# Softmax division moved behind the value products, first scores moved into the projection stage, and GpSimd's table building moved behind the attention heads

### What does this kernel compute?

```python
def sink_attend(scores, valid, sink, v, eq):
    scores = jnp.where(valid, scores, -jnp.inf)
    sink_col = jnp.broadcast_to(sink.astype(F32).reshape(N_KV_HEADS, GQA_GROUP, 1, 1), scores.shape[:-1] + (1,))
    probs = jax.nn.softmax(jnp.concatenate([scores, sink_col], axis=-1), axis=-1)[..., :-1]
    return jnp.einsum(eq, probs.astype(v.dtype), v)
...
for i in range(DEPTH):
    h = rmsnorm(x, norm_mix[i])
    if i % N_MIXERS == 0:
        o, nk, nv = swa_prompt(h, w_qkv[j], w_o[j], q_norm[j], k_norm[j], sinks[j])   # 16 heads of 64, window 128
    else:
        o, sr, si = s5_mixer(h, st_re[j], st_im[j], ...)                              # complex diagonal scan, GLU
    x = x + o
    o, cb = conv_ffn(rmsnorm(x, norm_ffn[i]), st_conv[i], w_up[i], conv_w[i], conv_b[i], w_down[i])
    x = x + o
```

### Which lines change?

The probabilities are no longer divided. The reciprocals of a pair's sums are spread over the 64 rows of each head by eight products against the identity, copied from PSUM by ScalarE, and multiplied into the value products by VectorE, which then makes the high and low parts. The sink's exponential is taken once per pair. The first two pairs' scores and masks, and the exponentials of the first two heads, go among qkv units 8 to 11, with PSUM banks of their own. Query statistics go to GpSimd (`pow`) instead of a square root on ScalarE and a reciprocal on VectorE. The decode tokens' scores, turns and outputs use free columns beside the heads' turned tiles. GpSimd starts its tables once the attention's results are stored, with two buffers, and makes the last table for all groups at once. In the state-space stage the skip tables are made a stage earlier, one scaled tile goes ahead of the second response copy, and GpSimd scales two tiles (3 and 4) instead of four (4 to 7).

```diff
             def attn_exp(a):
+                act.wait_ge(sem("maxed"), a // 2 + 1)
+                low, s = soft_of(a)
+                for blk in range(NB):
+                    v = probs_of(a)[:, blk * 256 + lowest(blk):blk * 256 + 256]
+                    ins = act.activation(v, v, ACT.Exp, bias=low[:, blk:blk + 1], scale=-1.0, accum_out=s[:, blk:blk + 1])
+                if a % 2:
+                    r = pair_soft(a // 2)[2]
+                    ins = act.activation(r, r, ACT.Exp)
+                ins.then_inc(sem("exp_done"), 1)
...
-                    elif u == 9:
-                        query_sd(0)
+                    elif u >= 10:
+                        attn_exp(u - 10)
...
-            def attn_out(j):
-                act.wait_ge(sem("pv_done"), j + 1)
-                act.activation(tiles(op_hi, j)[:, 0:SEQ], ps[:, out_bank(j), :], ACT.Copy).then_inc(sem("o_hi"), 1)
+            def recips_out(j):
+                act.wait_ge(sem("r_turned"), j + 1)
+                if j:
+                    act.wait_ge(sem("o_done"), j)
+                act.activation(recips[:], ps[:, 7, :], ACT.Copy).then_inc(sem("r_out"), 1)
...
             for j in range(NPR):
+                attn_turn(2 * j, {1: s_pT[:], 3: s_pT[:], 4: s_st[:, 0:64]}.get(j))
+                if j == 0:
+                    sample_scores()
+                recips_out(j)
                 if j + 1 < NPR:
                     attn_exp(2 * j + 2)
                 attn_turn(2 * j + 1)
...
-                after(dve.reciprocal(r, s))
-                for blk in range(NB):
-                    v = probs[a % 6][:, blk * 256 + lowest(blk):blk * 256 + 256]
-                    ins = ts(v, v, r[:, blk:blk + 1], None, ALU.mult)
-                ins.then_inc(sem("p_done"), 1)
+                dve.reciprocal(r, s).then_inc(sem("recip"), 1)
...
+            def attn_out(j, part):
+                o = heads_out[:]
+                if part == 0:
+                    dve.wait_ge(sem("pv_done"), j + 1)
+                    dve.wait_ge(sem("r_out"), j + 1)
...
+                    tt(o, ps[:, 6, :], recips[:], ALU.mult).then_inc(sem("o_done"), 1)
+                    dve.wait_ge(sem("o_done"), j + 1)
+                    dve.tensor_copy(tiles(op_hi, j)[:, 0:SEQ], o).then_inc(sem("o_hi"), 1)
+                else:
+                    dve.wait_ge(sem("o_hi"), j + 1)
+                    tt(tiles(op_lo, j)[:, 0:SEQ], o, tiles(op_hi, j)[:, 0:SEQ].bitcast(F32),
+                       ALU.subtract).then_inc(op_ready, 1)
...
+                if u >= 8:
+                    scores((u - 8) // 2, u % 2)
...
+            def reciprocals(j):
+                pe.wait_ge(sem("recip"), j + 1)
+                if j == 0:
+                    pe.wait_ge(sem("s_st_done"), 1)
+                else:
+                    pe.wait_ge(sem("r_out"), j)
+                r = pair_soft(j)[2]
+                for blk in range(NB):
+                    for e in range(2):
+                        c = 4 * e + blk
+                        ins = pe.matmul(ps[64 * e:64 * e + 64, 7, blk * P:(blk + 1) * P],
+                                        r[:, c:c + 1].to_broadcast([P, HD]), ident[:], start=True, stop=True)
+                ins.then_inc(sem("r_turned"), 1)
...
+            turn(0)
+            sample_scores()
+            query_stat(7)
+            sample_stat()
             for j in range(NPR):
-                turn(2 * j)
+                if j:
+                    turn(2 * j)
+                reciprocals(j)
                 if j + 2 < NPR:
                     scores(j + 2, 0)
...
+            pool.wait_ge(sem("attn_stored"), 1)
             for j in range(NJ):
-                if j >= 1:
-                    pool.wait_ge(sem("g_out"), 16 * j)
-                seed(bb, CH - 1, j)
+                if j >= 2:
+                    pool.wait_ge(sem(f"g_out{j % 2}"), 16 * (j // 2))
+                t = recd[j % 2]
+                seed(t, bb, CH - 1, j)
...
-            for k in range(KT // 2, KT):
+            for k in (3, 4):
                 v = u3[:, CH * k:CH * (k + 1), :]
...
                 if n == 2:
+                    act.wait_ge(sem("e_out"), 32)
...
+                if j == 3:
+                    dve.wait_ge(sem("u_in"), 16 * SPG * KT)
+                    dve.wait_ge(sem("u_in_late"), 16 * (CH + 2 - SPG) * KT)
+                    scale_u(0)
                 if j == 4:
                     responses_out(0)
...
                 if j == 0:
                     scale_u(2)
-                    skip(1)
                     responses_out(1)
...
-                    scale_u(3)
+                elif j < 4:
+                    scale_u(j + 4)
```

More of the change, by code:

```diff
@@ L119, in trunk_program @@
         new_rows, _ = place("new_rows", 512, at=D0 + 8 * KT * TOK + 8192)
-        probs = [place(f"probs{b}", NB * 256, at=HX + 4096 * b)[0] for b in range(6)]
+        TMP = D0 + 8 * KT * TOK
+        early = (D0 + 16640, D0 + 20736, D0 + 8192, D0 + 12288)
+        probs = [place(f"probs{a}", NB * 256, at=early[a] if a < 4 else HX + 4096 * (a % 6))[0] for a in range(10)]
         probsT = [place(f"probsT{b}", 7 * P, at=HX + 24576 + 3584 * b)[0] for b in range(2)]
-        mask, _ = place("mask", 256, at=HX + 31744)
+        mask, _ = place("mask", 256, at=D1 + 37248)
         ksT, _ = place("ksT", NS * 2 * P, at=D0 + 25088)
[L124 to L129, removed]
+        heads_out, _ = place("heads_out", SEQ, at=TMP)
+        recips, _ = place("recips", SEQ, at=TMP + 2048)
+        s_st, _ = place("s_st", P, at=TMP + 4096)
+        s_pr, _ = place("s_pr", P, at=TMP + 4608)
+        s_pT, _ = place("s_pT", P, at=TMP + 5120)
+        qn_sq, _ = place("qn_sq", 8 * NS, at=TMP + 5632)
+        q_st, _ = place("q_st", 65, at=D1 + 38272)
+        q_rs, _ = place("q_rs", 66, at=D1 + 38560)
+        kp = [place("kp0", TOK, at=TMP + 10240)[0]]
         k_rms = [place(f"k_rms{b}", TOK, at=D0 + 16384 + 2080 * b)[0] for b in range(2)]
-        qn_rms, _ = place("qn_rms", 8 * NS, at=D0 + 20544)
         up_row = [place(f"up_row{b}", UCOL, at=D1 + 2112 * b)[0] for b in range(2)]
@@ L192, in trunk_program @@
         NL = 9
-        pw, _ = place("pw", NL * 2 * 2 * GP)
-        ccd, _ = place("ccd", 4 * JQ * 2 * 2 * GC, at=BB)
+        pw, PW = place("pw", NL * 2 * 2 * GP)
+        ccd = [place(f"ccd{h}", 4 * JQ * 2 * 2 * GC, at=(BB, PW)[h])[0] for h in range(2)]
+        recd = [rec, place("rec1", JQ * 2 * P, at=D1 + 12672 + 16384)[0]]
+        e_all, _ = place("e_all", 2 * GP * NC, at=D1 + 12672)
         rsb = [sq[1], sqs]
@@ L282, in soft_of, with pair_soft, probs_of, score_bank @@
         def soft_of(a):
[L284 to L289, removed]
+            e = a % 2
+            low, s, _ = pair_soft(a // 2)
+            return low[:, 4 * e:4 * e + 4], s[:, 4 * e:4 * e + 4]
+        def pair_soft(j):
+            s = soft[:, 24 * (j % 3):24 * (j % 3) + 24]
+            return s[:, 0:8], s[:, 8:16], s[:, 16:24]
+        def probs_of(a):
+            return probs[a] if a < 4 else probs[4 + (a - 4) % 6]
+        def score_bank(j, half, e):
+            return 4 + e if j == 0 or (j == 1 and half == 0) else 2 * e + half
+        def head_bank(a):
+            return 0 if a % 2 and a >= 12 else 4
         def lowest(blk):
@@ L392, in _ @@
             sp.wait_ge(units_done, BASE["dn01"] + 2)
-            sp.wait_ge(sem("g_out"), 16 * NJ)
+            for b in range(2):
+                sp.wait_ge(sem(f"g_out{b}"), 16 * NJ // 2)
             for j in range(NJ):
@@ L491, in _ @@
             pool.dma_start(sink[:], i["sinks"].to_broadcast([P, HEADS])).then_inc(attn_in, 16)
-            for n in range(NS):
-                pool.dma_start(sink_row[n * HEADS:(n + 1) * HEADS, :], i["sink_col"]).then_inc(attn_in, 16)
+            for e in range(2):
+                for t in range(8):
+                    h, r = t // 4 * 8 + e * 4 + t % 4, e * 64 + t * NS
+                    pool.dma_start(sink_row[r:r + NS, :], i["sink_col"][h:h + 1, :].to_broadcast([NS, 1])
+                                   ).then_inc(attn_in, 16)
             for t, name in ((cw, "conv_w"), (cb, "conv_b"), (cbuf, "conv_buf")):
@@ L511, in _, with cmul @@
             pre_rows()
[L512 to L517, removed]
+            def cmul(o_re, o_im, a_re, a_im, b_re, b_im, conj=False, temps=None):
+                if temps is None:
+                    n = a_re.shape[2]
+                    temps = [ptmp[:, h * JQ * 64:h * JQ * 64 + JQ * n].rearrange("p (q n) -> p q n", q=JQ)
+                             for h in range(2)]
+                t0, t1 = temps
                 tt = pool.tensor_tensor
@@ new lines, in query_rstd @@
+            def query_rstd(r, lo, hi):
+                pool.wait_ge(sem("q_copied"), r + 1)
+                if r == 0:
+                    after(pool.memset(q_rs[:, 65:66], -0.5))
+                after(pool.tensor_scalar(q_st[:, lo:hi], q_st[:, lo:hi], EPS, None, ALU.add))
```

(239 more changed lines are left out.)

266 lines of the change are left out of this document (107 added, 159 removed).

### What did one profiled run look like?

One profiled execution on the slowest core, in us unless ns is written; L12 is line 12 of the kernel. 1 busy time (PEld: TensorE's weight loads), 2 busy tenths in 40 slices (PEclk: granted clock), 3 DMA queues, 4 the chain that ended last, 5 costly groups with the idle time before them and its releaser, 6 DMA issues.

```text
span 1171.4 us, 25292 instructions
## 1 busy us (share of the span) xinstructions
PE 1114.0 (95%) x9696; PEld 1090.7 (93%) x9696; DVE 729.4 (62%) x1188; ACT 460.0 (39%) x762; POOL 434.1 (37%) x877
## 2 busy tenths in 40 slices
PE   5999869999999999999997889999999999999998
PEld 5998658999999999999996789999999999999998
DVE  6876984678875337777338844547777533777732
ACT  5423763354443124444433333335444312444310
POOL 6007776778767888830248840000000000000000
PEclk9998989999999999999999899999999999999999
DMA  7422002323353233233757322222223322222322
GB/s 248 137 73 101 37 36 77 133 98 107 128 190 122 99 106 110 99 98 128 265 125 209 114 77 93 95 95 77 90 90 100 116 72 91 90 90 90 117 84 102
DMA packets 47802, 129.06 MB, mean 110 GB/s; under 512 B 12161, under 2 KB 17521, under 8 KB 47745
## 3 DMA queue, kind: packets, MB, share of 16 engines
q1 hardware_dynamic: 42272, 114.68, 29.9%
q0 software_dynamic: 5472, 13.63, 3.4%
HBM read 109.79 MB, written 18.21 MB: 109 GB/s over the span
## 4 chain that ended last, share of the span: by engine, by line
PE 64%; DVE 3%; issue 1%; ACT 1%; DVEq 0%; ACTq 0%
PE ps L1505 20%; PE ps L1507 20%; PE ps L1506 20%; PE ps L1815 1%; PE ps L1827 1%; DVE zst L1454 1%; PE ps L1836 0%; PE ps L1794 0%; PE ps L1751 0%; DVE rstd L1015 0%; DVE vrot L1442 0%; DVE vrot L1439 0%; DVE u_in L1375 0%; PE ps L1765 0%; ACT yc L963 0%
## 5 line engine op out<-in xcount | busy, mean ns | idle before, releaser
L1505 PE MATMUL ps<-hx_hi,w_hi 128*128 128x260 f32 x1600 | 456.7, 285 | 15.9 <-DVE w_lo L996 11.8
L1507 PE MATMUL ps<-hx_hi,w_lo 128*128 128x260 f32 x1600 | 454.1, 284 | 0.0
L1506 PE MATMUL ps<-hx_lo,w_hi 128*128 128x260 f32 x1600 | 452.7, 283 | 0.0
L674 ACT ACTIVATE w_hi<-w_raw 128x1024 fp32r<-128x1024 f32 (+1 forms) x156 | 175.7, 1126 | 453.4 <-PE ps L1507 453.4
L1505 PEld LDWEIGHTS ps<-hx_hi,w_hi 128*128 128x128 f32 x1600 | 303.2, 189 | 18.0 <-DVE w_lo L996 11.7
L1506 PEld LDWEIGHTS ps<-hx_lo,w_hi 128*128 128x128 f32 x1600 | 303.1, 189 | 0.1
L1507 PEld LDWEIGHTS ps<-hx_hi,w_lo 128*128 128x128 f32 x1600 | 303.1, 189 | 0.0
L996 DVE TENSOR_TENSOR w_lo<-w_raw,w_hi 128x1024 fp32r<-128x1024 f32 (+1 forms) x156 | 207.6, 1331 | 99.8 <-ACT w_hi L674 99.8
L1505 PE MATMUL ps<-hid_hi,w_hi 128*128 128x260 f32 x704 | 199.0, 283 | 0.9 <-DVE hid_lo L1326 0.9
L1507 PE MATMUL ps<-hid_hi,w_lo 128*128 128x260 f32 x704 | 198.7, 282 | 0.0
L1506 PE MATMUL ps<-hid_lo,w_hi 128*128 128x260 f32 x704 | 198.7, 282 | 0.0
(11 more groups left out here) (272 smaller groups left out, 1628.1 us busy)
## 6 DMA issues: line engine op xcount, KB each, us to landing
w_raw<-in_wup SPq DMA_DIRECT2D x88, 512.0 KB, 3.2
w_raw<-in_wdn SPq DMA_DIRECT2D x32, 704.0 KB, 4.1
w_raw<-in_wglu SPq DMA_DIRECT2D x16, 512.0 KB, 3.2
w_raw<-in_wqkv SPq DMA_DIRECT2D x12, 512.0 KB, 3.3
w_raw<-in_wo SPq DMA_DIRECT2D x8, 512.0 KB, 3.3
g_scr<-rec POOLq DMA_DIRECT2D x8, 512.0 KB, 3.2
c_scr<-rec POOLq DMA_DIRECT2D x8, 512.0 KB, 3.8
wst<-g_scr SPq DMA_DIRECT2D x8, 512.0 KB, 8.0
```

Of the source, the lines that this page charges most:

```text
L674: act.activation(w_hi[b][:, 0:kt * P], w_raw[b][:, 0:kt * P], ACT.Copy).then_inc(hi_done, 1)
L1505: pe.matmul(out, wh, xh, start=(k == 0), stop=False)
L1506: pe.matmul(out, wh, xl, start=False, stop=False)
L1507: ins = pe.matmul(out, wl, xh, start=False, stop=(k == kt - 1))
```

### How long did it take before?

| what | value |
|---|---|
| median of 3 runs | 1174.71 us (1171.3 to 1176.94) |
| profiled execution, its own time | 1173.18 us |
| its span in the profile | 1171.4 us |
| mean granted TensorE clock | 0.985 |
| busy: TensorE / VectorE / ScalarE / GpSimd | 95% / 62% / 39% / 37% |

### What was predicted before the run?

TensorE was taken to bound the whole kernel, except in attention, where a loop of engines does. The sum was 1174.7 - 9 (attention) - 3 (state-space stage), about 1162.5 us, with 1151 to 1171 as the range.

### Faster or slower?

Run time stayed within half a per cent, down by 0.49%.

The changed kernel took 1169.64 us (median of 5 runs, 1169.11 to 1170.09), the kernel before 1175.76 us in the same comparison (5 runs, 1171.3 to 1177.9): ratio 0.9951, 95% interval 0.9934 to 0.9968. It is 6.1 us faster; 12 us were forecast. Over 19 runs of the kernel before the median is 1174.83 us, 5.2 us above the changed kernel; the ratios of the experiments are to these. Its profiled execution took 1169.49 us, with a span of 1167.7 us. The profiled execution of the kernel before (1173.18 us) lay 2.6 us under its median, so the two spans differ by only 3.7 us.

A forecast was written before the change was run, and what follows sets the result against it.

The forecast's parts named there:

- GpSimd's tables: Before the state-space stage: tables start some 75 us later but are done before that stage needs them; no cost.
- Attention: Pair loop of engines between 120 and 183 us: without the 64 divisions, 54 us instead of 63, 9 us less.
- The 6.8 us: Attention's loop, time per pair after the change: 6.4 us of TensorE work plus 0.4 us of handshakes, down from 7.9.
- The spread of the reciprocals: Attention, TensorE: 64 small products at the value products' rate cost 5.1 us, bringing its work to about 51 us.
- VectorE's added work: Attention: eight copies added on VectorE, estimated at 4 us by the divisions' 448 ns, against 24.7 us of divisions removed.
- The score products moved ahead: Qkv stage: they lengthen it by about what they save behind it, so nothing was counted.
- The state-space stage: One scaled tile leaves the chain, skip tables leave VectorE, three later tiles come to it: 3 us less in all.
- The low clock reaching the qkv stage: Last 20 us of qkv: clock 0.66 costs 10 us, the 64 products add 5, for 1178 us; slower has chance 0.09.

### Why was the prediction right on the direction and wrong on the size?

The forecast was 1162.5 us, 12 us faster, in a range from 1151 to 1171; measured were 1169.64 us and 6.1 us. The time lies inside the range, near its slow end; the gain is half of what was forecast. The main cause of the measured outcome: attention and the state-space stage gained 12.3 us in the traces, and 9.0 us were given back in the first layer's second up projection, where GpSimd's widened table instructions held up VectorE. With that table made by instructions of at most 128 elements a partition, and nothing else changed, the kernel took 1159.16 us.

- **GpSimd's tables, counted at no cost. This step failed.** I looked only at whether the tables would be done in time. They started 94 us later (179.30 us instead of 85.01), not 75, and still were: the last was finished at 478 us, with the state-space stage well behind it. What I left out is which instructions they would now stand beside. The change makes the last table for all groups at once, by instructions of up to 1024 elements that take 1.9 to 3.3 us, and the delay puts them into a stage in which VectorE splits weights, convolves and gates, nearly all with two operands in SBUF. Those were held up behind GpSimd's: 8 VectorE instructions in 15.4 us, weights late by 6.7 us, and 2.2 us more at the lower clock after the pause. With the table's instructions cut to at most 128 elements a partition, VectorE did 17 in the same 15.4 us, and TensorE did not wait for weights at all in that stage. Making the last level twice cost another 4.1 us.
- **Attention, forecast at 9 us less; 6.0 in the traces.** VectorE is no longer what the loop of engines waits for: its wait for scores rose from 6.9 to 16.1 us. But whether the divisions alone did this is not shown, as GpSimd's tables left the stage with them. The size was wrong. All 9 us were to come from the loop, a pair from 7.9 to 6.8 us; from one pair's value products to the next a pair took 8.7 us before, for the 63 us were not eight full turns, and 8.2 after, so the loop gave 3.3 us. The 6.8 us were 6.4 of TensorE's work and 0.4 of handshakes. TensorE was busy for 6.5 us a turn, but stood idle for 1.7. The spread of the reciprocals was priced at 5.1 us, with each of its 64 products at the price of one record; the trace shows two records for each, 128 and 9.6 us, with ScalarE's copy behind them and VectorE's reciprocal ahead. With the spread made for the first pair alone a turn fell from 8.2 to 6.6 us and the kernel to 1159.48 us. So the new step took back 1.65 of the 2.1 us a pair that the rest of the change had freed (8.7 to 6.6). VectorE's added work was low too, 8.9 us for eight multiplications and eight copies against 4, but it had the time.
- **The score products moved ahead, counted as nothing.** The last qkv product was followed by other work at 101.05 us instead of 99.81, but the first pair's value products began at 117.96 instead of 120.65: the work ahead of the loop gave the other 2.7 us. Which of the pieces that moved there did it was not measured.
- **The state-space stage, forecast at 3 us less; 6.3 in the traces.** The direction was right, the size too small. TensorE's idle time in the stage fell by 5.2 us (18.0 to 12.8), where 3 were counted for the pieces that leave VectorE's chain, and its busy time by 1.1 us (63.70 to 62.62), with the granted clock at 0.98 instead of 0.96. With the old order put back the stage took 82.5 us instead of 75.6, and the kernel 1173.26 us.
- **The low clock reaching the qkv stage,** my way to a slower kernel, did not happen: from 80 to 100 us the granted clock was 1.00 and TensorE was busy 20.00 of 20 us. The clock was paid for in other places, 2.2 us of it behind the pause in the up projection.

That the two gains add up to 12.3 us, as forecast, is luck: attention gave 3.0 us less and the state-space stage 3.3 more. The missed 9.0 us of the tables therefore account for the shortfall in the traces, whose spans differ by 3.7 us; the medians differ by 6.1.

### What carries over to other kernels?

Before work of GpSimd is moved or widened, look at what VectorE does in the place it moves to: if that has two SBUF operands, the length of each GpSimd instruction is what VectorE may wait each time, so many short instructions can be cheaper than few long ones, though GpSimd itself ends later; here by 10.5 us of the kernel's time. A deferral of an engine off the path is free only if its new neighbours are. And a step that replaces another in a loop between engines is priced by its whole passage, the reciprocal ahead, the product and the copy behind, not by the busy time of one engine.

### What did the runs show of the hardware?

- An addition of 8 elements a partition on VectorE took up to 1.87 us, beside a GpSimd instruction of 2.24 us; its median is 161 ns.
- After TensorE stood still for 5.5 us the granted clock was 0.51 over the next 5 us, at the lower level, and 1.00 in the 5 us after.
- GpSimd's power took 5.45 us for 32 elements a partition and 3.08 us for 17; neither is among the waits of VectorE's masks.
